# Two row tiles per stage, made at the end of the preceding stage

## The edit

Six stages (gated delta preparation, second-block scan preparation, and in the third block context, gates, levels and linear attention) get their first two row tiles from the stage before: as its last work there, TensorE takes the two pieces of weights and fills the two banks, each once its last tile but one, or last, has been taken. In the new stage TensorE's count of tiles starts at two; ScalarE, VectorE and the stores still handle all its tiles. The banks' parity may be shifted by one (`shift`) so that both stages agree on them.

```diff
+CARRIED = 2
...
+def carry_row(pe, feed, x, bank, name, j):
+    w_hi, w_lo = feed.take(pe, name, j)
+    for c in range(DT):
+        last = product(feed.nc, bank, (w_hi[:, c], w_lo[:, c]), (x[0][:, c], x[1][:, c]), c == 0, c == DT - 1)
+    feed.spent(last)
...
 class Rows:
-    def __init__(..., ready=None, slots=None):
+    def __init__(..., ready=None, slots=None, carried=0):
+        self.shift = 1 if carried else 0
...
-        self.at = {"pe": 0, "act": 0, "dve": 0, "sp": 0}
+        self.at = {"pe": carried, "act": 0, "dve": 0, "sp": 0}
...
+    def bank(self, t):
+        return (t + self.shift) % 2
+
+    def wait_free(self, pe, t):
+        if self.jobs[t][2] in self.FREED:
+            pe.wait_ge(self.dve_free, self.count(t, self.FREED))
+        else:
+            pe.wait_ge(self.act_free, self.count(t, ("keep", "copy", "tanh", "silu")))
+
+    def carry(self, pe, jobs):
+        for n, (name, j, *_) in enumerate(jobs):
+            t = len(self.jobs) - 2 + n
+            self.wait_free(pe, t)
+            carry_row(pe, self.feed, self.x, self.acc[:, self.bank(t)], name, j)
...
 def stage_delta_rows(...):          # TensorE's program
                 rows_.tensor(pe, 15)
+                rows_.carry(pe, [("pb2", j) for j in range(CARRIED)])
...
 def stage_gdn_prepare(...):
-        rows_ = Rows(nc, core, s, feed, h, ps[:, 0:2], jobs)
+        rows_ = Rows(nc, core, s, feed, h, ps[:, 0:2], jobs, carried=CARRIED)
...
                 rows_.tensor(pe, 12)
+                rows_.carry(pe, [("z2", j) for j in range(CARRIED)])
...
 def third_block(...):
-                stage_third_begin(nc, core, feed, h, ps, (qk, attn, b), (scale1, shift1), v_tok)
-                stage_third_context(nc, core, feed, h, ps, z_rows + r_rows[:4], half, b, attn)
-                stage_third_gates(nc, core, feed, h, ps, r_rows[4:6] + gate_rows[:8], half, b, by_tok)
-                stage_third_levels(nc, core, feed, h, ps, conv_rows + r_rows[6:], half, qk, b, attn)
+                stage_third_begin(nc, core, feed, h, ps, (qk, attn, b), (scale1, shift1), v_tok, z_rows[:CARRIED])
+                stage_third_context(nc, core, feed, h, ps, z_rows + r_rows[:4], half, b, attn, r_rows[4:4 + CARRIED])
+                stage_third_gates(nc, core, feed, h, ps, r_rows[4:6] + gate_rows[:8], half, b, by_tok,
+                                  conv_rows[:CARRIED])
+                stage_third_levels(nc, core, feed, h, ps, conv_rows + r_rows[6:], half, qk, b, attn,
+                                   gate_rows[8:8 + CARRIED])
```

More of the change, by code:

```diff
@@ L828, with __init__ @@
     BENT, SHAPED = ("conv", "taps"), ("silu", "conv", "taps")
-    def __init__(self, nc, core, s, feed, x, acc, jobs, half=None, width=64, ready=None, slots=None):
+    def __init__(self, nc, core, s, feed, x, acc, jobs, half=None, width=64, ready=None, slots=None, carried=0):
         self.nc, self.core, self.feed, self.x, self.acc, self.jobs = nc, core, feed, x, acc, jobs
+        self.shift = 1 if carried else 0
         self.half, self.width, self.ready = half, width, ready
@@ L867, in tensor @@
             if t >= 2:
[L868 to L871, removed]
+                self.wait_free(pe, t - 2)
             for c in range(DT):
@@ L874, in tensor @@
                     pe.wait_ge(self.ready, c + 1)
-                last = product(self.nc, self.acc[:cols, t % 2, :self.toks], (w_hi[:, c], w_lo[:, c]),
+                last = product(self.nc, self.acc[:cols, self.bank(t), :self.toks], (w_hi[:, c], w_lo[:, c]),
                                (self.x[0][:, c], self.x[1][:, c]), c == 0, c == DT - 1)
@@ L883, in scalar @@
             cols = self.core.piece_shapes[self.core.pieces.index((name, j))][1]
-            src = self.acc[:cols, t % 2, :self.toks]
+            src = self.acc[:cols, self.bank(t), :self.toks]
             out = to if kind in self.KEPT else self.out[:cols, self.slot[t], :self.toks]
@@ L943, in vector @@
             if kind == "mix":
-                v.scalar_tensor_tensor(out=to[:, 1:], in0=self.acc[:cols, t % 2, :self.toks - 1], scalar=by[1][:cols],
+                v.scalar_tensor_tensor(out=to[:, 1:], in0=self.acc[:cols, self.bank(t), :self.toks - 1], scalar=by[1][:cols],
                                        in1=to[:, 1:], op0=ALU.mult, op1=ALU.add).then_inc(self.dve_free, 1)
@@ L950, in vector @@
                         dve.wait_ge(self.step, 2 * (n - 1) + r)
-                    v.scalar_tensor_tensor(out=to[:, lag:], in0=self.acc[:, t % 2, :self.toks - lag],
+                    v.scalar_tensor_tensor(out=to[:, lag:], in0=self.acc[:, self.bank(t), :self.toks - lag],
                                            scalar=self.half[:, 4 * by + 3 - lag:4 * by + 4 - lag], in1=to[:, lag:],
@@ L954, in vector @@
             if kind == "conv":
-                raw = self.acc[:, t % 2].rearrange("p (r w) -> p r w", w=w)
+                raw = self.acc[:, self.bank(t)].rearrange("p (r w) -> p r w", w=w)
                 out = self.out[:, self.slot[t]].rearrange("p (r w) -> p r w", w=w)
@@ L2143, in stage_rwkv_prepare @@
         jobs += [("g2", j, "tanh", dram["gates"][j * P:(j + 1) * P], None) for j in range(16)]
-        rows_ = Rows(nc, core, s, feed, h, ps[:, 0:2], jobs, slots=2)
+        rows_ = Rows(nc, core, s, feed, h, ps[:, 0:2], jobs, slots=2, carried=CARRIED)
         many = len(jobs)
@@ L2881, in vector_sum, with stage_third_begin @@
                                  ALU.add).then_inc(self.summed, 1)
-def stage_third_begin(nc, core, feed, h, ps, keep, mod, v_tok):
+def stage_third_begin(nc, core, feed, h, ps, keep, mod, v_tok, after):
     dram = core.dram
@@ L2980, in _ @@
                             state(2 * i + 1)
+                rows_.carry(pe, after)
             @block.scalar
@@ L3182, in vector_copies, with stage_third_context @@
         dve.wait_ge(self.copied, 2)
-def stage_third_context(nc, core, feed, h, ps, jobs, half, b, attn):
+def stage_third_context(nc, core, feed, h, ps, jobs, half, b, attn, after):
     dram = core.dram
@@ L3189, in stage_third_context @@
         s = core.scope(nc, ctx, "sctx")
-        rows_ = Rows(nc, core, s, feed, h, ps[:, 0:2], jobs, half)
+        rows_ = Rows(nc, core, s, feed, h, ps[:, 0:2], jobs, half, carried=CARRIED)
         many, early = len(jobs), 14
@@ L3336, in _, with stage_third_gates @@
                 rows_.vector(dve, many + 1)
-def stage_third_gates(nc, core, feed, h, ps, jobs, half, b, by_tok):
+def stage_third_gates(nc, core, feed, h, ps, jobs, half, b, by_tok, after):
     dram = core.dram
@@ L3406, in _, with stage_third_levels @@
                 rows_.vector(dve, many + 1)
-def stage_third_levels(nc, core, feed, h, ps, jobs, half, qk, b, attn):
+def stage_third_levels(nc, core, feed, h, ps, jobs, half, qk, b, attn, after):
     with ExitStack() as ctx:
         s = core.scope(nc, ctx, "levels")
-        rows_ = Rows(nc, core, s, feed, h, ps[:, 0:2], jobs, half)
+        rows_ = Rows(nc, core, s, feed, h, ps[:, 0:2], jobs, half, carried=CARRIED)
         q, k = qk[:, 0:4], qk[:, 4:8]
```

## The computation

```python
def second_block(x, c, ...):
    ...
    h = rms_norm_2(x, norm1_w[i]) * (1.0 + scale1) + shift1
    p = h @ w_in[i]
    qkv_a, z_a, b_a, a_a, p_b, gl_a, gl_b = split_cols(p, IN_SIZES)
    y_a = gated_deltanet(qkv_a, z_a, b_a, a_a, ...)
    y_b = rwkv7_time_mix(p_b, ...)
    ...
    merged = jax.nn.sigmoid(gl_a) * (y_a @ w_branch_gdn[i]) + jax.nn.sigmoid(gl_b) * (y_b @ w_branch_rwkv[i])
    x = x + gate1 * (merged @ w_out[i])
    ...

def third_block(x, c, ctx, ...):
    ...
    parts = _split_in(modulate(rms_norm_3(h_lat, norm1_w[layer]), sh1, sc1) @ w_in[layer])
    mix, _ = _mixer(parts, lp, states, latent_conv)      # gated linear attention and a state space scan
    h_lat = h_lat + g1 * mix
    ...
```

## Baseline

| what | value |
|---|---|
| median of the runs | 3573.69 us |
| times of the three runs (the profiled execution is not given a time apart from them) | 3573.57, 3576.36, 3573.69 us |
| span of the profiled execution | 3572.5 us |
| TensorE matmul busy | 3280.6 us, 92% |
| TensorE weight load busy | 2615.2 us, 73% |
| VectorE busy | 2137.5 us, 60% |
| ScalarE busy | 1255.3 us, 35% |
| GpSimd busy | 1363.7 us, 38% |
| DMA | 447.06 MB, 125 GB/s |

### Its profile

The page is one execution under the profiler, slowest core; times in us unless marked ns, Lnnn a source line. Parts: engine busy times, 40 slices in busy tenths (PEclk is TensorE's granted clock), DMA queues, the critical chain, the costliest instruction groups (busy, mean ns, idle before and its releaser), DMA issues. The chain is left out here.

```text
span 3572.5 us, 44627 instructions
## 1 busy us (share of the span) xinstructions
PE 3280.6 (92%) x17750; PEld 2615.2 (73%) x17750; DVE 2137.5 (60%) x2499; ACT 1255.3 (35%) x1906; POOL 1363.7 (38%) x625
## 2 busy tenths in 40 slices
PE   8999999999998899989999998979988758799997
PEld 5778777888766678967888867757876536678885
DVE  6586775889755575344746474867973677531012
ACT  4333433323244323233323342333432544332222
POOL 3434353444332234333444343326631222334442
PEclk9999999999999999999999999989999878899999
DMA  3223353474332246353444132423324555422322
GB/s 118 89 89 126 119 189 117 161 250 153 114 126 83 92 133 167 117 173 136 143 158 140 61 120 98 147 81 125 102 103 129 172 152 162 136 83 83 106 86 68
DMA packets 237262, 447.06 MB, mean 125 GB/s; under 512 B 59792, under 2 KB 119888, under 8 KB 230272
## 3 DMA queue, kind: packets, MB, share of 16 engines
q1 hardware_dynamic: 229984, 433.73, 37.5%
q10 hardware_dynamic: 7072, 10.49, 0.8%
HBM read 394.78 MB, written 49.37 MB: 124 GB/s over the span
## 5 line engine op out<-in xcount | busy, mean ns | idle before, releaser
L375 POOL TENSOR_TENSOR third_feed_lo<-third_feed_raw,third_feed_hi 128x1024 fp32r<-128x1024 f32 (+3 forms) x191 | 449.2, 2355 | 801.0 <-ACT third_feed_hi L368 783.0
L375 POOL TENSOR_TENSOR second_feed_lo<-second_feed_raw,second_feed_hi 128x1024 fp32r<-128x1024 f32 (+3 forms) x182 | 405.6, 2230 | 656.9 <-ACT second_feed_hi L368 627.7
L375 POOL TENSOR_TENSOR first_feed_lo<-first_feed_raw,first_feed_hi 128x1024 fp32r<-128x1024 f32 (+4 forms) x182 | 394.8, 2173 | 560.4 <-ACT first_feed_hi L368 550.6
L273 PE MATMUL shared_ps<-third_h_hi,third_feed_hi 128*128 128x512 f32 (+1 forms) x776 | 324.2, 418 | 55.5 <-ACT lgate_rows_out L894 11.9
L274 PE MATMUL shared_ps<-third_h_lo,third_feed_hi 128*128 128x512 f32 (+1 forms) x776 | 312.5, 403 | 0.0
L275 PE MATMUL shared_ps<-third_h_hi,third_feed_lo 128*128 128x512 f32 (+1 forms) x776 | 312.3, 402 | 0.0
L368 ACT ACTIVATE third_feed_hi<-third_feed_raw 128x1024 fp32r<-128x1024 f32 (+3 forms) x191 | 190.6, 1001 | 297.2 <-PE ffn_low L275 79.1
L368 ACT ACTIVATE second_feed_hi<-second_feed_raw 128x1024 fp32r<-128x1024 f32 (+3 forms) x182 | 173.9, 956 | 206.6 <-PE ffn_low L275 70.8
L368 ACT ACTIVATE first_feed_hi<-first_feed_raw 128x1024 fp32r<-128x1024 f32 (+4 forms) x182 | 168.7, 929 | 209.8 <-PE mixer_acc L275 80.5
L273 PE MATMUL mixer_acc<-first_h_hi,first_feed_hi 128*128 128x512 f32 x544 | 220.5, 405 | 7.5 <-DVE first_h_lo L1578 4.8
L273 PEld LDWEIGHTS shared_ps<-third_h_hi,third_feed_hi 128*128 128x128 f32 (+1 forms) x776 | 152.3, 196 | 100.8 <-issue 64.7
(11 more groups left out here) (773 smaller groups left out, 8024.5 us busy)
## 6 DMA issues: line engine op xcount, KB each, us to landing
third_feed_raw<-in_stream SPq DMA_DIRECT2D x156, 512.0 KB, 3.4
second_feed_raw<-in_stream SPq DMA_DIRECT2D x130, 512.0 KB, 3.5
first_feed_raw<-in_stream SPq DMA_DIRECT2D x120, 512.0 KB, 3.3
ffn_ada_w<-in_w_ada SPq DMA_DIRECT2D x48, 1024.0 KB, 5.3
shared_seg<-scratch_cum SPq DMA_DIRECT2D x32, 512.0 KB, 7.2
scratch_gates<-mixer_gate ACTq DMA_DIRECT2D x32, 256.0 KB, 2.1
mix_gin<-scratch_gates SPq DMA_DIRECT2D x32, 256.0 KB, 3.1
first_feed_raw<-in_stream SPq DMA_DIRECT2D x28, 256.0 KB, 3.2
```

Of the source, the lines that this page charges most:

```text
L273: nc.tensor.matmul(out, w_hi, x_hi, start=start, stop=False)
L375: eng.tensor_tensor(self.lo[:, p % self.cut, :n], self.raw[:, p % self.deep, :n], self.hi[:, p % self.cut, :n].bitcast(F32), ALU.subtract) ...
```

## A guess before measuring

The prediction took TensorE to bound the mixers, idle only at the stage ends. It summed 9.2 us gained at the gates end and 4.8 us at the other five to 14 us, giving 3560 us, between 3542 and 3577.

## Measured

New time over old: 1.0054, so slower.

The changed kernel took 3595.43 us (median of four runs, 3592.68 to 3600.21) against 3573.76 us of the kernel before on the same chip. The ratio is 1.0054, with a 95% interval of 1.0042 to 1.0067: slower by 19 us, between 15 and 24. The profiled execution took 3596.77 us at a span of 3594.9 us.

What follows compares the result with a forecast made beforehand.

Steps and rivals of the forecast that it cites:

- discounting the later start: At the five ends other than the gates end: of 9.5 us they can give, half, 4.8 us, counted as gain.
- strongest way to the other side: Five stages bound by their starting chain: 45 us lost, less 9.2 us at gates, 3609 us; slower by over 0.2%: 0.12.
- A wait put in the wrong place: At the end of the gates stage: its 11.9 us gap holds both tiles, so 9.2 us are gained.
- The price of a meeting: At the six stage ends: each meeting costs the smallest gap, 2.7 us, so 16.2 of 34.9 us must stay.
- TensorE as the bound: In the mixers: TensorE is busy nearly without a break inside stages and idle at six ends, together 34.9 us.

## Looking back

### Why the prediction was wrong

The prediction was 3560 us, 14 us faster; the kernel became 19 us slower.

**The main cause.** Two carried tiles are 10.9 us of work, with the meeting of the engines 11.2 us, put into gaps of 2.7 to 5.0 us at the ends of the third mixer's stages. So all engines start the next stage 6.2 to 8.5 us later, 29 us in all, and the stages become only 8.5 us shorter for it: most of TensorE's head start turns into waits for the other engines. Shown: with the change in the third mixer alone the kernel was 22.5 us slower, with the change in the second alone its time did not move (ratio 1.0002). And the levels stage, made to start 7.5 us later, lasted 210.2 us with two of its tiles made beforehand and 210.0 us with useless matmuls in their place. This last test was made for the levels stage alone; for the context, gates and linear attention stages it is read from how little shorter they became.

**The step that failed: discounting the later start.** The prediction took the idle time that could go at five ends, 9.5 us, and counted half of it as gain, as if a later start could only eat some of a gain. But the later start is not bounded by the gap; it is what the carried work has beyond the gap. In the third mixer the gaps were 2.7, 5.0, 3.7 and 4.4 us, and 11.2 us less these are 8.5, 6.2, 7.5 and 6.8 us, 29 us in all. Of it 8.5 us came back by the traces: 3.8 in the context stage, 1.7 in the gates, 1.6 in the levels (which the useless matmuls gave too), 0.4 in linear attention, and 1.1 in the first stage, which has no tiles ready and varies by more than that. 20.5 us are left there. The prediction did name this mechanism, as its strongest way to the other side, with 3609 us; that sum was too high, since it took a meeting for 2.7 us and allowed no stage to give anything back.

**A wait put in the wrong place.** The prediction read TensorE's longest wait of a row tile, 11.9 us for ScalarE in the gates stage, as the end of that stage, and counted 9.2 us of gain on it, two thirds of its sum. That wait is inside the stage, before its last two row tiles: ScalarE first evaluates the gates. It was 11.9 us after the change too. The end of the gates stage was another line, the wait of a product for the end of the block, 3.7 us.

**The price of a meeting.** I took the smallest gap, 2.7 us, for the price of the engines' meeting. Where TensorE's carried tile is the last work before it, the meeting took 0.3 us. This step erred against the change, and was not the one that decided.

**TensorE as the bound.** The prediction began from this: TensorE bounds the mixers, so two tiles less to do are a gain. That was true of the second mixer's first carried stage, true of the context stage for about one tile, and not true of the levels stage. This is how the levels stage looks in the profile: the busy time of each engine in 180 us of the levels stage (us, busy and instructions of PE, PEld, DVE, ACT, POOL, granted clock, DMA share, GB/s), first before, then after.

```profile
2440.00:2620.00 180.00, 175.71 (x968) 153.28 (x969) 166.94 (x177) 72.04 (x79) 114.31 (x48) 0.98 0.30 103
```

```profile
2456.00:2636.00 180.00, 172.75 (x959) 150.85 (x959) 168.51 (x180) 72.63 (x80) 113.27 (x48) 0.98 0.30 103
```

Before, TensorE is busy 98% of the time and VectorE 93%. From that alone one would take TensorE for the limit. After, VectorE is at 94%, TensorE at 96%, and the stage is no shorter. That VectorE's chain is what bounds it fits those shares, the wait for its `levels_x`, and VectorE's timetable, which was the same to 0.25 us with and without the two tiles ready. But no run took work from VectorE, so this stays argued; shown is that TensorE does not bound the stage. In the second mixer's gated delta preparation VectorE was busy 49.5 of 112 us before and TensorE 105.8, and that stage did give back its head start: it began 6.7 us later and the one after it only 1.1 us later, with two more tiles already made.

In the context stage, TensorE's last own matmul came 148.5 us after the stage's start before, 142.2 us with one tile ready and 144.7 us with two (146.8 to 148.7 us where nothing was carried). So with one tile its whole 5.4 us came back, and with two only 3.8 of 10.9 us. The rest is in TensorE's waits: for ScalarE's `sctx_rows_bend` 7.2 us before, 7.1 with one tile and 11.0 with two, for VectorE's `sctx_steps_cum` 1.8, 2.7 and 5.0 us.

**What was right.** The gaps at the ends were real and could be filled. With one tile of 5.4 us instead of two, at the same six ends, the kernel was faster than before: ratio 0.9959 (0.9942 to 0.9977), 15 us.

### What to carry to other kernels

Work moved ahead of a meeting of the engines is free only as long as it fits into what the slowest other engine leaves there; beyond that it delays every engine, and pays only where the next stage gives the time back. So measure the gap and cut the work to it (here one tile of 5.4 us gained 15 us, two lost 19). Before counting on a head start, look at the new stage from its first instruction: if the other engines' chain paces it, the engine that comes ready waits, even if it was busy 98% of the time before. And look where in the stage a wait stands, by its time in the timeline, before you take it for the stage's end.

### What the runs showed that was not expected

The meeting of the engines at the end of a stage costs very little, 0.3 us from TensorE's last matmul to its first of the new stage; what looked like its price, gaps of 2.7 to 6.1 us before, was the tail of the other engines. A busy share of 98% for TensorE did not make it the limit.

An idle TensorE also lost its clock. This is the linear attention stage's start after the change, where two tiles less were left to do while VectorE began (columns as above; before, TensorE was busy for 19.12 of the first 25 us of this stage at a granted clock of 0.77):

```profile
2658.00:2683.00 25.00, 6.06 (x18) 3.72 (x16) 20.67 (x13) 10.40 (x9) 11.43 (x3) 0.55 0.41 131
```

TensorE is busy for 6.06 of 25 us, and the granted clock falls to 0.55, that is to its 1.2 GHz level for most of the stretch. The Trainium skill, "TensorE: Matmul & The Clock Gate", Part 1, says that the idle array is gated to half its clock until activity releases it; the trace agrees, with the 0.55. The lower clock is not what the time was lost to: the stage lasted 115.0 us after and 115.4 us before.
